# Expert weights read as one 16 KB run per partition, with transposes that step through columns to match

## The chip, the cores and the metric

One core of one Trainium2 chip runs the whole program. The metric is the device time of one execution in microseconds (us): 1321.85 us for the kernel before, the median of three runs. The program is one inference step: 256 prompt tokens and 8 decode tokens go through a 2-layer decoder trunk, all in float32.

## The reference, cut to what matters

Layer 0 mixes tokens by dilated window attention, layer 1 by a pooling mixer. Each layer ends in a mixture of experts, and only that stage is touched here. For every token two of 16 experts are chosen, and each chosen expert computes a gated two-layer network of width 512 on the normalised token of width 1024:

```python
def experts(args):
    ub, gb = args                               # tokens (n, 1024), gates (n, 16)
    a = jnp.einsum('td,edf->tef', ub, wg)       # wg: w_gate (16, 1024, 512)
    c = jnp.einsum('td,edf->tef', ub, wu)       # wu: w_up   (16, 1024, 512)
    hh = jax.nn.silu(a) * c * gb[:, :, None]
    return jnp.einsum('tef,efd->td', hh, wd)    # wd: w_down (16, 512, 1024)
```

A sum over the 1024 (or 512) input rows of a weight matrix may be taken in any order, as long as the rows of the weights and the columns of the token are split in the same way.

## The kernel before

The work before the experts fills the first 618 us of the profile: a projection to queries, keys and values (L1018), decode attention, prompt attention by heads (L1076 to L1110), the output projection (L1129), a norm and the router (L1132 to L1160). Layer 1 has a shorter front part, the pooling mixer, between about 920 and 1010 us.

**The expert stage.** The 16 experts of a layer are taken in 8 pairs (`all_rounds`, L297). A pair has one round, or more where an expert has over 64 tokens (`CAP`); in this profile each pair has one, so there are 16 rounds over both layers. A round on TensorE (`one_round`, L1165) goes like this:

1. Gather (L1174): two groups of three accumulating products pick the 128 token slots of the pair out of `u_tok`, columns 0 to 511 into `bank[0]` and columns 512 to 1023 into `bank[1]`. VectorE copies the first to `u_rows` (L923, semaphore `rows_dve`), ScalarE the second (L704, `rows_act`).
2. Transposes (L1177 to L1182): four 128 x 128 blocks of the first half of `u_rows` into `bank[4]` once `rows_dve` is there, then four of the second half into `bank[5]` once `rows_act` is there. Each increments `slots_turned` after its four; VectorE copies `bank[4]` (L925) and ScalarE `bank[5]` (L706) to `u_slots`. Block k of `u_slots` holds columns 128k to 128k+127 of the tokens, one per partition.
3. Three small products for the way back (L1184), then a wait for both copies.
4. Gate and up products (L1196, called in L1199 and L1200): 32 instructions each, two experts side by side in 64 columns of the array. ScalarE makes the silu, VectorE the product `hid_rows` (L928).
5. Four transposes of `hid_rows` (L1203), copied to `hid` by VectorE (L930).
6. Down products (L1207, again L1196), 64 instructions in two halves, and eight products that spread the result back to the tokens (L1214), added to `hT` by VectorE (L933).

**The weights.** Six slots of 2 MB on chip (`slot`, L123; `SLOTS`, L273) hold gate, up and down weights of the two experts of a pair, one slot each. SyncE (SP) loads them from DRAM: `expert` (L386) is one load of 2 MB on 128 partitions. With the rearrangement `(k p) f -> p k f` (L270 to L272) partition p of a gate or up matrix holds rows p, 128+p, ..., 896+p: eight runs of 2 KB that lie 256 KB apart in DRAM. For down it is four runs of 4 KB, 512 KB apart. `next_pair` (from L416) loads the next pair: the two gate loads once the gate products of this round are done (`gates_done`), then one 1 MB piece of a cache that is moved from DRAM to DRAM (`move`, L331), the two up loads after `ups_done`, and the two down loads after both halves of the down products (`y_half`). Each loads into the slot that has just come free, so the load of a kind of weights has almost a whole round until its use. The semaphores `ring_full` tell TensorE that a slot is full (`weights_there`, L1166).

All of these loads go through SP's own DMA queue, in order with 168 cache moves in all (8 batches of 21 pieces). Twenty-three moves stand in that queue right behind the last loads for the first two pairs of layer 0, ahead of the loads of the first `next_pair`; thirty more stand between the layers.

Of the kernel before, what the change touches and what calls it, by code (L numbers as in the profile page):

```python
# [12 lines left out]
P = 128  # L13
# [30 lines left out]
def build(nc, x_prompt, x_sample, cache_w128, cache_w512, cache_w2048, state_pool, w_qkv, q_norm,  # L44
# [7 lines left out]
    KT = D // P  # L52
# [7 lines left out]
    FT = w_gate.shape[3] // P  # L60
# [24 lines left out]
    with ExitStack() as ctx:  # L85
# [13 lines left out]
        ident = sb("ident", [P, P])  # L99
# [32 lines left out]
        def cut(start, shape, region=scratch):  # L132
# [6 lines left out]
            if len(shape) > 1:  # L139
# [41 lines left out]
        u_rows = y_pair  # L181
# [9 lines left out]
        hid_rows = cut(8208, (FT * P,))  # L191
# [16 lines left out]
        bank = [ctx.enter_context(nc.psum_tensor(f"bank{n}", [P, 512], F32)) for n in range(8)]  # L208
# [35 lines left out]
        rows_dve, rows_act, slots_turned = sem("rows_dve"), sem("rows_act"), sem("slots_turned")  # L244
# [22 lines left out]
        k_strided = [c[0].rearrange("b (s d) w h e -> b w s d (h e)", d=d)[:, 0, :, 0, :] for c, d in zip(caches, DILATIONS)]  # L267
        v_strided = [c[0].rearrange("(x b) (s d) w h e -> x w s b d (h e)", b=HALF, d=d)[:, 1, :, :, 0, :]
                     for c, d in zip(caches, DILATIONS)]
        expert_w = (w_gate.rearrange("l e (k p) f -> (l e) p k f", p=P),  # L270
                    w_up.rearrange("l e (k p) f -> (l e) p k f", p=P),
                    w_down.rearrange("l e (k p) f -> (l e) p k f", p=P))  # L272
        SLOTS = ((2, 3, 4), (5, 0, 1))  # L273
        FIRST_USES = (RING_WO + 1, RING_WO + 1, RING_WO, 0, 0, 0)


        def norm_sums(pe, n):
            pe.wait_ge(squares_ready, n + 1)
# [708 lines left out]
        def _(pe):  # L987
# [12 lines left out]
            for g in range(G):  # L1000
                last = mm(bank[4 + g][0:H, 0:BV], tab[:, g * H:(g + 1) * H], bucket_p[0:NB + 1, g, :], start=True, stop=True)
# [5 lines left out]
            with pe.Fori(0, G) as g:  # L1007
                for s in range(NZ + 3):
                    if s < NZ:
# [6 lines left out]
                        at = s % TPC * P  # L1016
                        for k in range(KT):
                            last = mm(z_bank[s % 4][:, 0:T], w[:, k, at:at + P], uT[:, k, :], start=(k == 0), stop=(k == KT - 1))  # L1018
                        last.then_inc(z_ready, 1)
                    if 1 <= s <= NQK:  # L1020
                        n = s - 1
# [4 lines left out]
                    if s >= 3:  # L1026
                        n = s - 3
# [12 lines left out]
            for g in range(G):  # L1040
                at = g * (P + 1)
# [123 lines left out]
            def one_round(q, p, layer):  # L1165
                def weights_there(s):  # L1166
                    pe.wait_ge(ring_full[s], p * 16 + 16 * (layer * NP + FIRST_USES[s] + 1))


                pe.wait_ge(pick_ready, q + 1)  # L1170
                sizes = (P, P, NS)
                for a in range(2):
                    for b in range(3):
                        last = mm(bank[a][:, :], pick[0:sizes[b], b, :], u_tok[0:sizes[b], b, a * 512:(a + 1) * 512],  # L1174
                                  start=(b == 0), stop=(b == 2))
                    last.then_inc(gathered, 1)
                for a, copied in enumerate((rows_dve, rows_act)):  # L1177
                    pe.wait_ge(copied, q + 1)
                    for k in range(4):
                        at = (4 * a + k) * P  # L1180
                        last = nc.tensor.transpose(bank[4 + a][:, k * P:(k + 1) * P], u_rows[:, at:at + P], ident[:])
                    last.then_inc(slots_turned, 1)  # L1182
                for b in range(3):
                    last = mm(bank[6][:, b * P:b * P + sizes[b]], pick_gate[0:sizes[b], b, :], ident[0:sizes[b], 0:sizes[b]],  # L1184
                              start=True, stop=True)
                last.then_inc(place_made, 1)
                pe.wait_ge(slots_dve, q + 1)
                pe.wait_ge(slots_act, q + 1)

                def both_experts(out, lhs, w, k_tiles, columns):  # L1190
                    for e in range(2):
                        weights_there(SLOTS[e][w])
                    for k in range(k_tiles):
                        for e in range(2):
                            rows = slice(e * CAP, (e + 1) * CAP)
                            last = mm(out[rows, :], lhs[:, k, rows], weights[e][w][:, k, columns], start=(k == 0), stop=(k == k_tiles - 1))  # L1196
                    return last

                both_experts(bank[2], u_slots, 0, KT, slice(0, FT * P)).then_inc(gates_done, 1)  # L1199
                both_experts(bank[3], u_slots, 1, KT, slice(0, FT * P)).then_inc(ups_done, 1)  # L1200
                pe.wait_ge(hid_rows_ready, q + 1)
                for f in range(FT):
                    last = nc.tensor.transpose(bank[0][:, f * P:(f + 1) * P], hid_rows[:, f * P:(f + 1) * P], ident[:])  # L1203
                last.then_inc(hid_turned, 1)
                pe.wait_ge(hid_ready, q + 1)
                for a in range(2):
                    both_experts(bank[4 + a], hid, 2, FT, slice(a * 512, (a + 1) * 512)).then_inc(y_half, 1)  # L1207
                pe.wait_ge(place_ready, q + 1)
                for m in range(KT):
                    if m % 4 == 0:  # L1210
                        pe.wait_ge(y_copied, q * 2 + (m // 4 + 1))
                    if m >= 4:
                        pe.wait_ge(spread_added, q * KT + (m - 3))
                    mm(spread_bank[m % 4][:, 0:T], y_pair[:, m * P:(m + 1) * P], place, start=True, stop=True).then_inc(spread, 1)  # L1214
# [32 lines left out]
            for b in range(3):  # L1247
                n = P if b < 2 else NS
# [71 lines left out]
```

## Time and profile before

| what | value |
|---|---|
| median of 3 runs | 1321.85 us (1315.8 to 1324.28) |
| the profiled execution | 1312.74 us |
| its span, from the first to the last instruction | 1311.0 us (1.74 us lie around it) |
| TensorE (PE) busy | 1100.4 us, 84% of the span |
| VectorE, ScalarE, GpSimd busy | 436.1, 227.9, 223.8 us |
| moved by DMA | 462.63 MB in 132562 packets, 353 GB/s on average |
| time of the packets of SP's and the other engines' hardware queue, share of 16 DMA engines | 91.9% |
| mean granted clock of TensorE | 0.931 |

The profile is one execution. Busy shares are over the whole span; where a stage has its own limit, the chain of waits and the windows of that stage tell it. A TensorE weight load (PEld) loads the stationary operand of the product that follows it, and overlaps the products before it. In a transpose the block that is turned is the stationary operand: in the last transposes of the kernel (L1250), where a block has 8 columns, the trace shows the weight load with 128x8 and the product with 128x128.

### The profile page before, as it was taken

The numbers are of one execution on the slowest core, as the hardware profiler recorded it, in microseconds if no ns is written. First come the engines' busy times: TensorE is split into PE (matmuls) and PEld (weight loads), VectorE is DVE, ScalarE is ACT, GpSimd is POOL, SyncE is SP. The second block draws the span as 40 slices with busy tenths as digits, with TensorE's granted clock in tenths as the row PEclk, the third lists the DMA queues.
The fourth block names the chain that finished last, engine by engine and source line by source line (L and its number), as shares of the span: only waits on it lengthen the run. The fifth ranks groups of instructions, "written<-read, shape, count | busy, mean of one in ns | idle before, by whom it ended". The sixth has DMA issues, their size and how long they took to land.

```text
span 1311.0 us, 15085 instructions
## 1 busy us (share of the span) xinstructions
PE 1100.4 (84%) x4961; PEld 659.9 (50%) x4962; DVE 436.1 (33%) x837; ACT 227.9 (17%) x508; POOL 223.8 (17%) x466
## 2 busy tenths in 40 slices
PE   0799899989959899973979999999464999999998
PEld 0488778877832588862323333333352333333333
DVE  0354845745750266213101111111733101111112
ACT  0122122112210144111111111111101111111110
POOL 0001421420430122002222211220002222222100
PEclk9899999999977799975989999999775999999999
DMA  9898899999879998899999999999999999999998
GB/s 320 289 329 328 335 352 396 369 354 387 317 263 365 385 344 300 325 321 334 308 401 398 399 378 369 370 371 370 395 327 331 344 385 382 365 375 379 388 370 296
DMA packets 132562, 462.63 MB, mean 353 GB/s; under 512 B 12112, under 2 KB 20192, under 8 KB 129808
## 3 DMA queue, kind: packets, MB, share of 16 engines
q1 hardware_dynamic: 118768, 440.29, 91.9%
q0 software_dynamic: 5536, 18.88, 3.9%
q10 hardware_dynamic: 8232, 3.13, 1.0%
q8 instruction: 14, 0.23, 0.1%
q14 instruction: 12, 0.10, 0.0%
HBM read 455.19 MB, written 183.41 MB: 487 GB/s over the span
## 4 chain that ended last, share of the span: by engine, by line
PE 53%; DVE 8%; issue 4%; DMA 3%; ACT 2%; SPq 2%; POOL 1%; ACTq 1%; POOLq 0%; DVEq 0%
PE bank L1196 24%; PE bank L1174 7%; PE bank L1214 4%; PE bank L1129 2%; PE bank L1061 2%; DMA ring_lo<-in_w_up_dram 2%; PE bank L1108 1%; PE bank L1138 1%; PE bank L280 1%; PE bank L1068 1%; PE bank L1088 1%; PE bank L1096 1%; PE bank L1184 1%; SPq L331 1%; SPq L386 1%
## 5 line engine op out<-in xcount | busy, mean ns | idle before, releaser
L1196 PE MATMUL bank<-ring_lo,scratch 128*64 128x512 f32 x1024 | 340.1, 599 | 9.1 <-DMA ring_lo<-in_w_up_dram 4.5
L1018 PE MATMUL bank<-uT,ring_lo 128*128 128x264 f32 x1152 | 273.3, 392 | 8.6 <-DVE uT L293 6.0
L1018 PEld LDWEIGHTS bank<-uT,ring_lo 128*128 128x128 f32 x1152 | 217.7, 193 | 48.4 <-issue 9.5
L1196 PE MATMUL bank<-region_a,scratch 128*64 128x512 f32 x512 | 228.3, 599 | 12.5 <-DVE scratch L930 12.5
L1196 PEld LDWEIGHTS bank<-ring_lo,scratch 128*64 128x64 f32 x1024 | 106.1, 138 | 148.2 <-issue 141.3
L1174 PE MATMUL bank<-scratch 128*128 128x512 f32 (+1 forms) x192 | 99.4, 645 | 40.4 <-POOL scratch L556 24.9
L760 DVE RECIPROCAL scratch<-scratch 128x264 f32<-128x264 f32 x48 | 86.5, 1802 | 108.8 <-ACT scratch L612 108.8
L1196 PEld LDWEIGHTS bank<-region_a,scratch 128*64 128x64 f32 x512 | 67.9, 137 | 80.3 <-issue 64.0
L933 DVE TENSOR_TENSOR hT<-bank,hT 128x264 f32<-128x264 f32 x128 | 55.4, 433 | 126.5 <-PE bank L1214 125.1
L928 DVE TENSOR_TENSOR scratch<-bank,scratch 128x512 f32<-128x512 f32 x16 | 11.1, 692 | 250.4 <-PE bank L1196 250.4
L1174 PEld LDWEIGHTS bank<-scratch 128*128 128x128 f32 (+1 forms) x192 | 32.1, 192 | 100.5 <-issue 75.5
L539 POOL TENSOR_TENSOR small<-epsc 128x1 f32<-128x1 f32 x65 | 13.0, 200 | 364.6 <-PE bank L1184 349.9
L713 ACT ACTIVATE scratch<-bank 128x512 f32<-128x512 f32 x32 | 19.1, 597 | 247.4 <-PE bank L1196 247.4
L1214 PE MATMUL bank<-scratch 128*128 128x264 f32 x256 | 61.2, 392 | 0.0
L476 POOL COPY region_a<-scratch 128x264 f32<-128x264 f32 x48 | 24.4, 509 | 214.8 <-DVE scratch L761 214.4
L1214 PEld LDWEIGHTS bank<-scratch 128*128 128x128 f32 x256 | 47.3, 190 | 20.3 <-issue 13.0
L554 POOL TENSOR_SCALAR scratch<-slot_no,scratch 128x64 f32<-128x64 f32 (+1 forms) x96 | 56.2, 586 | 0.7 <-issue 0.3
L771 DVE TENSOR_TENSOR ring_lo<-ring_lo,scratch 128x1024 f32<-128x1024 f32 x24 | 42.4, 1765 | 12.7 <-POOL scratch L468 12.2
L606 ACT ACTIVATE scratch<-bank 128x264 f32<-128x264 f32 x48 | 18.7, 391 | 155.0 <-PE bank L1018 155.0
L543 POOL COPY scratch<-scratch 128x6 f32 x16 | 3.1, 191 | 240.8 <-issue 240.8
L556 POOL TENSOR_SCALAR scratch<-slot_no,scratch 128x64 f32<-128x64 f32 (+1 forms) x96 | 42.1, 439 | 0.0
L468 POOL PARTITION_BROADCAST scratch<-scratch x24 | 33.0, 1376 | 39.5 <-DVE scratch L772 19.1
(219 smaller groups left out, 1163.2 us busy)
## 6 DMA issues: line engine op xcount, KB each, us to landing
out_dram<-in_cache_kv_w_dram SPq DMA_DIRECT2D x128, 1023.5 KB, 17.2
ring_lo<-in_w_up_dram SPq DMA_DIRECT2D x32, 2048.0 KB, 17.1
ring_lo<-in_w_qkv_dram SPq DMA_DIRECT2D x18, 2048.0 KB, 13.5
ring_lo<-in_w_gate_dram SPq DMA_DIRECT2D x16, 2048.0 KB, 10.3
region_a<-in_w_down_dram SPq DMA_DIRECT2D x16, 2048.0 KB, 17.6
region_a<-in_w_gate_dram SPq DMA_DIRECT2D x16, 2048.0 KB, 15.0
ring_lo<-in_w_down_dram SPq DMA_DIRECT2D x16, 2048.0 KB, 18.9
out_dram<-in_cache_kv_w_dram SPq DMA_DIRECT2D x32, 1022.0 KB, 32.2
```

The costliest lines, as they stand in the source:

```text
L468: nc.gpsimd.partition_broadcast(q_rep[b % 2][:, :], q_row[at:at + 1, b % 3, :], channels=P).then_inc(q_spread, 1)
L554: nc.gpsimd.tensor_scalar(pick_gate[0:n, b, at], slot_no[0:n, :], pair_at[0:n, 0, b, e:e + 1], pair_at[0:n, 1, b, e:e + 1], ALU.is_equal, ...
L556: last = nc.gpsimd.tensor_scalar(pick[0:n, b, at], slot_no[0:n, :], pair_at[0:n, 0, b, e:e + 1], None, ALU.is_equal)
L760: chain(vec.reciprocal(zri[:, n % 2, :], zr[:, n % 2, :]))
L771: chain(vec.tensor_tensor(k_tile, k_tile, q_rep[b % 2][:, :], ALU.mult))
L933: vec.tensor_tensor(hT[:, m, :], spread_bank[m % 4][:, 0:T], hT[:, m, :], ALU.add).then_inc(spread_added, 1)
L1018: last = mm(z_bank[s % 4][:, 0:T], w[:, k, at:at + P], uT[:, k, :], start=(k == 0), stop=(k == KT - 1))
L1061: last = mm(bank[3 + a][rows, :], p_masked[:, b % 2, g, rows], slot(g)[:, at:at + 512], start=(half == 0 and g == 0 and b % 2 == 0), stop= ...
L1129: last = mm(bank[m % 2][:, 0:T], w[:, f % 4, m * P:(m + 1) * P], oT[:, f, :], start=(f == 0), stop=(f == KT - 1))
L1174: last = mm(bank[a][:, :], pick[0:sizes[b], b, :], u_tok[0:sizes[b], b, a * 512:(a + 1) * 512], start=(b == 0), stop=(b == 2))
L1196: last = mm(out[rows, :], lhs[:, k, rows], weights[e][w][:, k, columns], start=(k == 0), stop=(k == k_tiles - 1))
L1214: mm(spread_bank[m % 4][:, 0:T], y_pair[:, m * P:(m + 1) * P], place, start=True, stop=True).then_inc(spread, 1)
```

## The change

The weights are split over the partitions the other way. Partition p of a gate or up matrix now holds rows 8p to 8p+7, which are one run of 16 KB in DRAM, and of a down matrix rows 4p to 4p+3, also 16 KB. To match, the transposes take every 8th column of `u_rows` (block k has columns k, k+8, ..., k+1016) and every 4th of `hid_rows`. Each of the first four blocks now needs columns of both halves of `u_rows`, so both copies are awaited before the first transpose. The counts of instructions and semaphores stay as they were.

```diff
-        expert_w = (w_gate.rearrange("l e (k p) f -> (l e) p k f", p=P),
-                    w_up.rearrange("l e (k p) f -> (l e) p k f", p=P),
-                    w_down.rearrange("l e (k p) f -> (l e) p k f", p=P))
+        expert_w = (w_gate.rearrange("l e (p k) f -> (l e) p k f", p=P),
+                    w_up.rearrange("l e (p k) f -> (l e) p k f", p=P),
+                    w_down.rearrange("l e (p k) f -> (l e) p k f", p=P))
...
+        def by_weight_row(v, n):
+            return v.rearrange("t (p k) -> t k p", k=n)
...
-                for a, copied in enumerate((rows_dve, rows_act)):
-                    pe.wait_ge(copied, q + 1)
+                pe.wait_ge(rows_dve, q + 1)
+                pe.wait_ge(rows_act, q + 1)
+                for a in range(2):
                     for k in range(4):
-                        at = (4 * a + k) * P
-                        last = nc.tensor.transpose(bank[4 + a][:, k * P:(k + 1) * P], u_rows[:, at:at + P], ident[:])
+                        last = nc.tensor.transpose(bank[4 + a][:, k * P:(k + 1) * P], by_weight_row(u_rows, KT)[:, 4 * a + k, :], ident[:])
                     last.then_inc(slots_turned, 1)
...
                 for f in range(FT):
-                    last = nc.tensor.transpose(bank[0][:, f * P:(f + 1) * P], hid_rows[:, f * P:(f + 1) * P], ident[:])
+                    last = nc.tensor.transpose(bank[0][:, f * P:(f + 1) * P], by_weight_row(hid_rows, FT)[:, f, :], ident[:])
                 last.then_inc(hid_turned, 1)
```

## Rows read from the trace of the kernel before

**Rows 1.** The page: span, granted clock and DMA share in slices, chain's lines
```profile
span 1311.0 us, 15085 instructions
...
PEclk9899999999977799975989999999775999999999
DMA  9898899999879998899999999999999999999998
...
PE bank L1196 24%; PE bank L1174 7%; PE bank L1214 4%; PE bank L1129 2%; PE bank L1061 2%; DMA ring_lo<-in_w_up_dram 2%; PE bank L1108 1%; PE bank L1138 1%; PE bank L280 1%; PE bank L1068 1%; PE bank L1088 1%; PE bank L1096 1%; PE bank L1184 1%; SPq L331 1%; SPq L386 1%
```

**Rows 2.** Chain of waits through one round of layer 0: start us, us, what
```profile
738.70 6.01 PE bank L1174 x12
...
744.73 0.61 ACT scratch L704
...
745.38 0.66 PE bank L1181 x4
...
747.01 13.97 PE bank L1196 x64
...
761.82 0.67 PE bank L1203 x4
...
763.26 7.09 PE bank L1196 x32
770.35 3.76 PE bank L1214 x16
...
775.22 1.12 PE bank L1174 x2
```

**Rows 3.** The same chain, gathers of the second and last round of layer 1
```profile
1049.11 6.01 PE bank L1174 x12
...
1268.16 6.01 PE bank L1174 x12
```

**Rows 4.** Waits of PE from 600 to 740 us: total us, times, longest
```profile
PE bank L1196 <- DMA ring_lo<-in_w_up_dram: 4.5, 1, 4.5
...
PE bank L1196 <- DMA region_a<-in_w_gate_dram: 1.4, 1, 1.4
```

**Rows 5.** Timeline of SP and PE around the first two rounds of layer 0
```profile
567.84 15.05 SPq L331 DMA_DIRECT2D out_dram<-in_cache_kv_w_dram  x23
...
657.04 5.14 SPq L386 DMA_DIRECT2D ring_lo<-in_w_up_dram  x2
...
679.16 8.78 PE L1196 MATMUL bank<-ring_lo,scratch 128*64 128x512 f32 x32 [4.50 <-DMA ring_lo<-in_w_up_dram]
```

**Rows 6.** Windows in one round: engines' busy us, then granted clock, DMA share, GB/s
```profile
738.00:746.00 8.00, 7.20 (x22) 2.98 (x23) 1.43 (x3) 0.60 (x1) 0.00 (x0) 1.00 1.05 391
746.00:754.00 8.00, 7.79 (x41) 3.09 (x41) 0.01 (x1) 2.27 (x3) 6.70 (x16) 1.00 1.03 410
754.00:755.00 1.00, 1.00 (x8) 0.37 (x6) 0.00 (x0) 0.60 (x1) 0.00 (x0) 1.00 0.71 283
755.00:756.00 1.00, 1.00 (x6) 0.30 (x4) 0.00 (x0) 0.00 (x0) 0.39 (x3) 1.00 0.40 145
```

**Rows 7.** Timeline of PE's weight loads in that round: start us, us of the group
```profile
745.38 0.42 PEld L1181 LDWEIGHTS bank<-ident,scratch 128*128 128x128 f32 x4 [0.34 <-ACT scratch L704]
...
745.76 0.53 PEld L1184 LDWEIGHTS bank<-ident,scratch 128*128 128x128 f32 x4
```

**Rows 8.** Weight loads by form (busy us, mean ns), and one group at half clock
```profile
L1138 PEld LDWEIGHTS bank<-wr,uT 128*128 128x128 f32 x64 | 13.9, 330 | 12.5 <-DVE uT L293 12.4
L1181 PEld LDWEIGHTS bank<-ident,scratch 128*128 128x128 f32 x128 | 13.4, 141 | 17.5 <-issue 12.1 <-ACT scratch L704 5.4
...
L1184 PEld LDWEIGHTS bank<-ident,scratch 128*128 128x128 f32 x64 | 8.4, 192 | 0.0
...
580.57 3.60 PE L1138 MATMUL bank<-wr,uT 128*128 128x20 f32 x16 [5.77 <-DVE uT L293]
```

**Rows 9.** The page's count of DMA packets by size
```profile
DMA packets 132562, 462.63 MB, mean 353 GB/s; under 512 B 12112, under 2 KB 20192, under 8 KB 129808
```

## The prediction

> **What bounds the kernel now.** I read the page first: TensorE and the DMA engines both look full, with DMA at nine tenths or more in nearly every slice [rows 1]. A change of DMA layout therefore looks as if it could buy time, and the question is which of the two ends last in the stage that is touched. The chain of waits answers it: its largest item by far is L1196, the expert products, with 24% of the span, and loads of weights (w_up) have 2% [rows 1]. I then followed the chain through one round [rows 2]. It runs from the gather at 738.70 to the next gather at 775.22, 36.52 us, and every link is TensorE, a copy that TensorE waits for, or an issue gap: gather 6.01, the copy L704 0.61, transposes, gate and up products 13.97, transposes L1203, down products 7.09, spreading 3.76. No load is in it. In layer 1 the six rounds from 1049.11 to 1268.16 take 219.05, or 36.51 each [rows 3]. So a steady round is bound by TensorE.
>
> The DMA is close behind. In the same round the up weights pass at 391 GB/s and the down weights at 410 GB/s with a share of 1.03 to 1.05; the queue runs dry only around 754 to 756 (shares 0.71 and 0.40, so about 0.29 + 0.60 = 0.9 us idle) [rows 6]. It has about one microsecond to spare in 36.5.
>
> One place in the expert stage does wait for weights. In the second round of layer 0 TensorE waits 1.4 us for a gate load and 4.5 us for an up load [rows 4]. The up loads were issued at 657.04 and used at 679.16, 22.1 us later [rows 5], though 4.19 MB at 391 GB/s take 10.7 us: the rest is the queue's backlog, which began with the 23 cache moves issued from 567.84 [rows 5]. After that wait the 32 up products took 8.78 us [rows 5] where 32 take 7.09 in a steady round [rows 2].
>
> **The change part by part.**
>
> *Loads.* 64 gate and up loads of 1024 packets and 32 down loads of 512 packets become 96 loads of 128 packets, so 81,920 packets become 12,288 and the page's 132562 [rows 9] would be 62,930. Long runs are not cut: 132562 - 129808 = 2754 packets have 8 KB or more [rows 9], and the 168 moves with 16 runs of 64 KB each make 2688 of them. The price per packet follows from the two sizes that the round has. Per engine (a sixteenth), 2 KB at 24.4 GB/s is 83.8 ns and 4 KB at 25.6 GB/s is 159.8 ns [rows 6]; so 2 KB cost 76.0 ns and a packet 7.8 ns. An estimate from these for 16 KB is 8 x 76.0 + 7.8 = 616 ns, or 425 GB/s. A round's weights would take 29.6 us instead of 21.5 + 10.2 = 31.7. In steady rounds that is worth nothing, since the chain has no load: the DMA's 0.9 us of idle time becomes some 3 us.
>
> It pays at the one wait. Ahead of and with the late up loads stand two gate loads: 8.39 MB, 21.5 us at 391, 19.7 at 425, so 1.7 us earlier. The last up and down load before the moves give 0.4 + 0.2 more if the queue is never dry in between. I take 2.0 us between 1.7 and 2.3. TensorE's own delays before that point (below) do not count: even in the dear case below they would bring it there about as early as the weights.
>
> *The common wait.* Before, four transposes start during ScalarE's copy, and after it only four are left: weight loads from 745.38, and L1184's begin at 745.76 [rows 7], 0.38 us for four. Now all eight stand behind the copy. The first four lose their cover: +0.38 us per round. Behind them in TensorE's queue stand the three small products and the gate products; ScalarE's copy L706 comes later by as much, and so does everything of the round.
>
> *Reading with a step.* The block that is turned is the stationary operand, so the weight load reads with a step of 32 bytes (`u_rows`) or 16 bytes (`hid_rows`). No row of this kernel has such a load, so I bound it. Below: nothing; no gain is possible, the same elements are read. Four transposes now take (0.42 - 0.14)/3 = 0.093 us from load to load with loads of 141 ns [rows 7, 8]. A first neighbour is L1184, an ordinary float32 product whose load takes 192 ns [rows 8]: there four go at (0.53 - 0.19)/3 = 0.113 us [rows 7], since a load runs under the product before it. A far one is L1138 at half clock: loads of 330 ns [rows 8], 16 in 3.60 us, 0.225 each [rows 8], bound by the load because the products have only 20 columns.
>
> I take the neighbour, a load of 192 ns, because it is the nearest row in which a load of the same 128 x 128 block is slower at full clock. Then the eight transposes cost 8 x 0.113 + 0.05 (first load longer) - 0.38 = 0.57 us more, with the common wait in it, and the four of L1203 4 x 0.02 + 0.05 = 0.13: 0.70 us per round. With free steps it is 0.38. At the far bound: 8 x 0.225 + 0.19 - 0.38 = 1.61, and 4 x 0.132 + 0.19 = 0.72, so 2.33.
>
> The Trainium skill's page "SBUF — State Buffer", section "Door 1: The DMA port swizzle (why `[64,N]` ≈ `[32,N]`)", speaks against this change: memory lines have 16 bytes, at least two reads per line are needed for full rate, and each read that goes to a new line pays. With steps of 16 and 32 bytes in float32 every element is on a new line. No run here shows it yet; at half the rate the load would be about the neighbour's and the sum as below, and the page gives no other figure.
>
> *Sum.* Sixteen rounds pay, but what TensorE loses in the first round and in the second before its up products is swallowed by the wait for the up loads. That leaves 14 x 0.70 + 0.13 = 9.9 us, less 2.0: +7.9. On the profiled execution of 1312.74 (span 1311.0 and 1.74 around it) this makes 1320.6. The median of the runs is 9.1 us above that execution; I add the 7.9 to the median: 1329.8, +0.6%. About 1%, 13.2 us, is what a measurement of this kernel can tell from no change.
>
> **The rivals.**
>
> *Steps are free.* The load hides under the product before it. 14 x 0.38 - 2.0 = +3.3: 1325.2. For it speaks that even 192 ns loads are nearly hidden [rows 7].
>
> *Steps are dear (slower).* The weight load becomes what TensorE waits for, at L1181 and L1203. It decides once a load takes more than about 210 ns, twice the pace of now; at L1138's pace it is 14 x 2.33 + 0.72 - 2.0 = +31.3: 1353. For it: nothing in the trace shows what a step does. Against: a load has 0.11 us of cover in every transpose.
>
> *The queue catches up (faster).* If the loads gain more than I think, or wait less behind the moves, all of the second round's loss goes: 4.5 + 1.4 us of waits and about 1.7 us of slow up products. Then -7.6 + 16 x 0.38 = -1.5 with free steps: 1320. It can't be much more, as only this one place waits for weights.
>
> *The 16 KB runs are slower (slower).* Sixteen engines then read far apart runs at once, and the weights need 31.7 + 0.9 + 0.7 = 33.3 us per round or more to matter: 12.58 MB in that time is 378 GB/s. Below it the rounds wait for loads; at 350 GB/s, 36.0 us, each is 2.7 us longer again: 1330 + 14 x 2.7 = 1368. Against it: going from 2 to 4 KB made loads faster [rows 6].
>
> *The runs are not joined.* If a load still goes as 2 KB and 4 KB packets, the 2.0 us go: 1331.8.
>
> **How the numbers follow.** Neighbour's load, 1329.8, with the runs joined or not: 0.35 (its own range 1326 to 1334). Free steps: 0.33. Dear steps: 0.17. The queue catches up: 0.08. Slower runs: 0.07. The likeliest gives 1329.8. The range goes from 1318, just under the case in which the queue catches up, to 1350, into the dear steps; slower runs and the dearest steps, some 0.15, stay out. Slower by over 1% (above 1335.1) are slower runs, dear steps and a little of the first case: 0.26. Faster by over 1% (below 1308.6) has no case that reaches it, and I leave 0.04 for the second round varying. The rest, 0.70, is within 1%.
>
> **What would show it.** Packets fall to about 62,930. Weights pass at about 425 GB/s, and the DMA has some 3 us idle per round. In a steady round all eight weight loads of L1181 follow ScalarE's copy. Their mean is about 190 ns (141 if steps are free, over 210 if dear), and the round takes 37.2 us (36.9; 38.8). The up products of the second round start some 2 us earlier. I am wrong if a load appears in the chain of a steady round, or if a round grows by over a microsecond.

## The result, and the profile after

The changed kernel takes 1333.38 us (median of four runs, 1331.33 to 1336.19) against 1322.86 us for the kernel before, timed beside it (four runs, 1315.80 to 1324.28). The ratio is 1.0089, with a 95% interval from 1.0061 to 1.0116: 10.5 us slower, and within 1%. The forecast was 1329.8.

The profiled execution took 1331.33 us. Most of its functions stand four lines lower than before: the gather is L1178, the first transposes L1185, the small products L1188, the expert products L1200, the last transposes L1207, the spreading L1218, and `hid_rows` is made in L932. From the page of the changed kernel, span, granted clock and DMA share in 40 slices, and packets:

```profile
span 1329.6 us, 15101 instructions
...
PEclk9899899989967699976999999999666999999999
DMA  9899799999879989899999888988999888888996
...
DMA packets 62930, 462.63 MB, mean 348 GB/s; under 512 B 12112, under 2 KB 20192, under 8 KB 47888
```

The packets have more than halved, exactly to the forecast 62,930, so the runs are joined. In the expert rounds, where the slices showed 9 nearly throughout [rows 1], there are now 8s. The DMA has become freer, and the program slower.

The chain of waits through the round that answers to [rows 2], in the changed kernel: start in us, us, what.

```profile
740.24 6.01 PE bank L1178 x12
...
746.27 0.61 ACT scratch L708
746.88 0.14 issue
747.02 1.13 PE bank L1185 x8
...
749.12 13.97 PE bank L1200 x64
763.09 0.03 issue
...
763.93 0.76 PE bank L1207 x4
...
765.46 7.09 PE bank L1200 x32
772.55 3.76 PE bank L1218 x16
...
777.38 3.03 PE bank L1178 x6
```

From gather to gather this is 37.14 us, where it was 36.52 [rows 2]; 37.2 was forecast. As before, no load is in the chain. From the start of the gather to the first gate product it takes 749.12 - 740.24 = 8.88 us (8.31 in [rows 2]): +0.57, all behind ScalarE's copy L708. There all eight transposes now stand in the chain with 1.13 us, where four stood with 0.66, and the issue gap ahead of them is 0.14 us instead of 0.04. From the end of the up products to the first down product it takes 765.46 - 763.09 = 2.37 us, 0.09 more than the 2.28 in [rows 2]. Below I call this stretch the pause: in it TensorE does only the four transposes of L1207. It is these that grew, from 0.67 us for the four [rows 2] to 0.76; the rest of the pause, in which TensorE stands, is 1.61 us in both kernels.

TensorE's weight loads of the two groups of transposes in the changed kernel, grouped by line and shape: line, form, count, then busy us and mean ns of one, and the idle time before.

```profile
L1185 PEld LDWEIGHTS bank<-ident,scratch 128*128 128x128 f32 x128 | 15.5, 194 | 25.2 <-issue 25.2
...
L1207 PEld LDWEIGHTS bank<-ident,scratch 128*128 128x128 f32 x64 | 8.9, 209 | 27.8 <-DVE scratch L932 27.8
```

Both were 141 ns before [rows 8]; 192 was forecast. The timeline of weight loads (start, us of the whole group) gives their pace:

```profile
746.99 0.97 PEld L1185 LDWEIGHTS bank<-ident,scratch 128*128 128x128 f32 x8 [1.58 <-issue]
```

From one load to the next it is (0.97 - 0.19)/7 = 0.111 us, where 0.113 was forecast.

The weights. Windows of the same round in the changed kernel (busy us of PE, PEld, DVE, ACT and POOL, then granted clock, DMA share, GB/s):

```profile
738.00:746.00 8.00, 6.93 (x18) 2.60 (x16) 2.30 (x5) 0.50 (x1) 0.00 (x0) 1.00 1.01 430
746.00:752.00 6.00, 5.01 (x29) 2.80 (x30) 0.69 (x1) 2.87 (x4) 2.96 (x7) 1.00 1.01 431
753.00:755.00 2.00, 2.00 (x12) 0.74 (x10) 0.00 (x0) 0.00 (x0) 2.00 (x5) 1.00 0.10 41
755.00:757.00 2.00, 2.00 (x12) 0.70 (x10) 0.00 (x0) 0.60 (x1) 0.71 (x4) 1.00 0.00 0
```

The weights pass at 430 GB/s, where up weights had 391 and down weights 410 [rows 6] and 425 was forecast. In the four microseconds from 753 the queue is idle for 1.8 + 2.0 = 3.8 us; before it was 0.9 us in the round. That time is not used, since TensorE sets the round.

The waits of PE from 600 to 745 us in the changed kernel (in all, times, longest), where the one gain was expected:

```profile
PE bank L1200 <- DMA ring_lo<-in_w_up_dram: 2.7, 1, 2.7
...
PE bank L1200 <- DMA ring_lo<-in_w_down_dram: 1.2, 1, 1.2
```

Before, it was 4.5 us for up and 1.4 for gate [rows 4]. The up products of the second round start 681.31 - 622.32 = 58.99 us after the first gather, where it was 679.16 - 618.00 = 61.16: 2.2 us earlier. 2.0 was forecast.

That agreement is of one profile. In a second profile of the changed kernel (its second measurement, under "The pause filled") they start only 682.07 - 621.31 = 60.76 us after the first gather, 0.4 us earlier than before. Its wait in the same stretch, and the chain's line of these products:

```profile
PE bank L1200 <- DMA ring_lo<-in_w_up_dram: 4.1, 1, 4.1
...
682.07 8.81 PE bank L1200 x32
```

Over all twelve profiles of this document it is 61.2 to 62.9 us in the six with the old layout of the gate and up weights, and 57.5 to 60.8 in the six with the new one, 2.8 us less on average. So the gain is there, but a single profile cannot give its size.

So far the size of each part is about as forecast. What was not forecast is in other rounds. The chain of the changed kernel in the fourth round of layer 0, and a window in it:

```profile
837.44 0.70 DVE scratch L932
...
838.19 0.76 PE bank L1207 x4
...
839.72 8.78 PE bank L1200 x32
```

```profile
820.00:838.00 18.00, 16.34 (x80) 6.37 (x78) 1.25 (x2) 3.46 (x5) 7.24 (x19) 1.00 0.74 297
840.00:844.00 4.00, 4.00 (x12) 1.12 (x10) 0.00 (x0) 0.00 (x0) 0.00 (x0) 0.57 1.18 508
```

The same 32 down products take 8.78 instead of 7.09 us. TensorE ran the up products at the full 2.4 GHz (granted clock 1.00). Then came the pause, and in the first four microseconds of the down products the granted clock is 0.57 on average, so for most of that time it stood at the lower level of 1.2 GHz. I call this a fall. It costs 8.78 - 7.09 = 1.69 us. The changed kernel's chain has three, at 839.72, 1047.50 and 1160.89, in the 14 rounds that count (the last six of layer 0 and the eight of layer 1). In the chain before, the down products of all 14 take 7.09 us. (In the changed kernel the first round of layer 0 has one more, at 648.95; the wait for the up loads that comes behind it swallows it.)

### The profile page after: what moved, and what is told of

Its sections match the earlier page's. It is cut to its first block, busy times and chain, and to the rows that moved or that the text cites. A ratio compares the mean times of both kernels' runs of the same rounds, so it can differ in the third digit from the quotient of the medians.

```text
span 1329.6 us, 15101 instructions
## 1 busy us (share of the span) xinstructions
PE 1114.1 (84%) x4961; PEld 672.3 (51%) x4962; DVE 436.3 (33%) x837; ACT 228.0 (17%) x508; POOL 222.8 (17%) x466
## 2 busy tenths in 40 slices
DMA packets 62930, 462.63 MB, mean 348 GB/s; under 512 B 12112, under 2 KB 20192, under 8 KB 47888
## 4 chain that ended last, share of the span: by engine, by line
PE 69%; DVE 9%; issue 5%; DMA 3%; ACT 2%; POOL 1%; ACTq 1%; DVEq 0%; POOLq 0%; SPq 0%
PE bank L1200 25%; PE bank L1022 13%; PE bank L1178 7%; PE bank L1218 4%; DMA ring_lo<-in_w_down_dram 2%; PE bank L1133 2%; PE bank L1065 2%; DVE ring_lo L775 1%; PE bank L1092 1%; PE bank L284 1%; PE bank L1185 1%; PE bank L1112 1%; PE bank L1100 1%; PE bank L1142 1%; PE bank L1072 1%
## 5 line engine op out<-in xcount | busy, mean ns | idle before, releaser
L1200 PE MATMUL bank<-ring_lo,scratch 128*64 128x512 f32 x1024 | 343.5, 601 | 6.2 <-issue 3.5
L1022 PE MATMUL bank<-uT,ring_lo 128*128 128x264 f32 x1152 | 276.9, 395 | 8.5 <-DVE uT L297 6.0
L1200 PE MATMUL bank<-region_a,scratch 128*64 128x512 f32 x512 | 233.3, 610 | 12.9 <-DVE scratch L934 11.8
L1200 PEld LDWEIGHTS bank<-ring_lo,scratch 128*64 128x64 f32 x1024 | 106.9, 138 | 142.6 <-issue 139.0
L1178 PE MATMUL bank<-scratch 128*128 128x512 f32 (+1 forms) x192 | 99.2, 644 | 40.5 <-POOL scratch L560 24.8
L1200 PEld LDWEIGHTS bank<-region_a,scratch 128*64 128x64 f32 x512 | 69.0, 140 | 84.7 <-issue 68.7
L932 DVE TENSOR_TENSOR scratch<-bank,scratch 128x512 f32<-128x512 f32 x16 | 11.1, 692 | 239.1 <-PE bank L1200 239.1
L1178 PEld LDWEIGHTS bank<-scratch 128*128 128x128 f32 (+1 forms) x192 | 32.2, 194 | 100.3 <-issue 75.2
L1218 PE MATMUL bank<-scratch 128*128 128x264 f32 x256 | 61.2, 392 | 0.0
L1218 PEld LDWEIGHTS bank<-scratch 128*128 128x128 f32 x256 | 47.3, 190 | 20.3 <-issue 13.0
## 6 DMA issues: line engine op xcount, KB each, us to landing
ring_lo<-in_w_qkv_dram SPq DMA_DIRECT2D x18, 2048.0 KB, 13.7
region_a<-in_w_down_dram SPq DMA_DIRECT2D x16, 2048.0 KB, 13.6
```

## The experiments

The theory behind the forecast: the common wait and the slower stepped weight load make every round longer, and the new layout earns 2 us at one place. The rivals to be told apart: the layout itself costs something; the steps cost more than the weight load shows; the falls are a cost of their own, which comes from the pause. All times are medians; ratios are against the kernel before on the same chip.

### The common wait alone

The kernel before, with both copies awaited ahead of the first transpose:

```diff
-                for a, copied in enumerate((rows_dve, rows_act)):
-                    pe.wait_ge(copied, q + 1)
+                pe.wait_ge(rows_dve, q + 1)
+                pe.wait_ge(rows_act, q + 1)
+                for a in range(2):
```

> The kernel before with the two waits ahead of all eight transposes; rows and layout as before. Theory (the transposes cost it): loads of weights stay at 141 ns, a steady round goes from 36.52 to 36.9 us (+0.38), in all 14 x 0.38 = +5 us over the kernel before. Rival 1 (the new layout of the weights costs it, the transposes nothing): 36.5 us per round and no change in all. Rival 2 (TensorE's clock falls more often once a gap in front of its work is longer): besides the 0.38 some rounds have a stretch of products at the lower clock, about 1.7 us each.

Measured: 1324.53 us (12 runs) against 1321.42 (19 runs), ratio 1.0021 (0.9997 to 1.0044). The chain of waits in its round:

```profile
755.47 0.61 ACT scratch L704
756.08 0.14 issue
756.21 1.06 PE bank L1182 x8
```

Its round takes 786.46 - 749.44 = 37.02 us, 0.50 more than before. Of this, 1.06 - 0.66 = 0.40 are the four uncovered transposes (0.38 forecast) and 0.10 is the longer issue gap, which the forecast did not have. In that gap the trace shows an instruction that the kernel before has not: one of the two waits is carried out by an instruction of its own, once per round. The view of line L1178, the wait for `rows_act`, in this run (PEldq is TensorE's sequencer; count, then ns least, median, most):

```profile
L1178 PEldq EVENT_SEMAPHORE  x16: 51/51/51, 636.0 to 1291.2; - x16
```

In the kernel before, the first transpose of each half carries its one wait itself. So the program's calls are as many as before, but the chip runs 16 instructions more, in the changed kernel too (15101 against 15085 [rows 1]). Fourteen times 0.50 is 7.0 us, just above the interval (up to 5.8 us); 14 x 0.38 = 5.3 lies in it. Its pause is 2.28 us as before, and no steady round has a fall.

### The layout alone

New layout of all three weights, transposes as before (blocks side by side, two waits). Instead of stepping, the columns are put in order where `u_tok` is written, once per layer, and where `hid_rows` is written, once per round:

```diff
+        expert_w = (w_gate.rearrange("l e (p k) f -> (l e) p k f", p=P),
+                    w_up.rearrange("l e (p k) f -> (l e) p k f", p=P),
+                    w_down.rearrange("l e (p k) f -> (l e) p k f", p=P))
...
-                    vec.tensor_copy(u_tok[0:n, b, 0:D // 2], bank[2 * b][0:n, :]).then_inc(u_tok_dve, 1)
+                    vec.tensor_copy(u_tok[0:n, b, :].rearrange("t (k j a) -> t j a k", k=KT, j=KT)[:, 0:4],
+                                    bank[2 * b][0:n, :].rearrange("t (j a k) -> t j a k", j=4, k=KT)).then_inc(u_tok_dve, 1)
...
-                vec.tensor_tensor(hid_rows, bank[3][:, :], silu, ALU.mult).then_inc(hid_rows_ready, 1)
+                vec.tensor_tensor(hid_rows.rearrange("t (k p) -> t p k", k=FT), bank[3].rearrange("t (p k) -> t p k", k=FT),
+                                  silu.rearrange("t (p k) -> t p k", k=FT), ALU.mult).then_inc(hid_rows_ready, 1)
```

> The new layout of the weights with transposes that read without a step and with the old waits: the columns are permuted where u_tok (six copies per layer) and hid_rows are written. Theory: weight loads of 141 ns, a steady round of 36.5 us, weights at 425 GB/s, about 2 to 3 us less than the kernel before, all of it in the first two rounds of layer 0. If VectorE or ScalarE write slower with a step, hid_rows shows it with more than 0.69 us. Rival 1: about 10 us more than the kernel before, with loads of weights in the chain of rounds. Rival 2: no stretch at the lower clock in a steady round.

Measured: 1331.48 us (8 runs), ratio 1.0074 (1.0045 to 1.0102). This looks as if the layout cost 10 us. The chain of two of its rounds:

```profile
728.23 1.04 DVE scratch L930
...
730.75 7.09 PE bank L1199 x32
...
765.11 1.04 DVE scratch L930
...
767.63 8.71 PE bank L1199 x32
```

The weight loads of its transposes are back at 141 ns. But VectorE takes 1.04 us for `hid_rows` where it took 0.70, and that stands in the chain: the pause is 2.62 us and a round without a fall 36.85. And four of its 14 steady rounds have a fall. By the sum, 14 x 0.33 - 2.2 = +2.4 without them, and four times some 1.65 more make +9.0, against +10.1 measured. So this run did not separate the layout from my way of undoing the steps; the two below did.

### The steps alone

Old layout, but common wait and stepped transposes as in the change; `u_tok` and `hid_rows` are written so that the stepped blocks hold the old columns:

```diff
+                vec.tensor_tensor(hid_rows.rearrange("t (p k) -> t k p", k=FT), bank[3].rearrange("t (k p) -> t k p", k=FT),
+                                  silu.rearrange("t (k p) -> t k p", k=FT), ALU.mult).then_inc(hid_rows_ready, 1)
...
+                        last = nc.tensor.transpose(bank[4 + a][:, k * P:(k + 1) * P], by_weight_row(u_rows, KT)[:, 4 * a + k, :], ident[:])
...
+                    last = nc.tensor.transpose(bank[0][:, f * P:(f + 1) * P], by_weight_row(hid_rows, FT)[:, f, :], ident[:])
```

> The old layout of the weights with the stepped transposes and the common wait: u_tok and hid_rows are written so that the steps give the old blocks. Theory: weight loads of about 194 ns (step of 8) and 212 ns (step of 4), a steady round of 37.1 us, in all 14 x 0.6 = +8 to +9 us over the kernel before, that is 2 to 3 us more in the first two rounds of layer 0 than the changed kernel. Rival 1: no change against the kernel before. Rival 2: as the theory, and stretches at the lower clock as in the changed kernel, +2 to +6 us more.

Measured: 1335.15 us (6 runs), ratio 1.0101 (1.0069 to 1.0132). TensorE's weight loads of its transposes, by line and shape, from 690 to 900 us:

```profile
L1188 PEld LDWEIGHTS bank<-ident,scratch 128*128 128x128 f32 x40 | 4.8, 193 | 7.9 <-issue 7.9
...
L1210 PEld LDWEIGHTS bank<-ident,scratch 128*128 128x128 f32 x24 | 3.4, 210 | 12.6 <-DVE scratch L934 12.6
```

With 2 KB runs the loads take 193 and 210 ns, as in the changed kernel, so it is the step, and not how the weights arrive, that makes them slower. Its round takes 37.50 us, of which 0.37 are again the stepped write of `hid_rows` (1.07 us), and the pause is 2.74. Fourteen times 0.98 is 13.7 us, and the one fall adds 8.66 - 7.09 = 1.6; measured are 13.7 (9.1 to 17.4), more than the 8 to 9 that were expected. A fall in the second round of layer 0 (8.76 us, at 696.36), behind the wait for the up loads, adds 1.7 to the sum, which is then 17.0, near the upper end. One thing does not fit what follows: with the longest pause of all this run has one fall only in its 14 steady rounds, at 1051.53 in the first round of layer 1.

### A ladder of steps

Behind the last transposes of the kernel before, twelve transposes each that read `region_a` with a step of 1, 2, 3, 4, 6, 8, 16 and 32 floats, then ordinary products of the same size with step 1 and 8 in the stationary or the moving operand (eight each, which are 16 instructions in the trace). There is one run of it, for its profile:

```diff
+            for n in range(12):
+                nc.tensor.transpose(bank[6][:, 0:P], region_a[:, 0:6 * P:6], ident[:])
...
+            for n in range(8):
+                mm(bank[6][:, 0:P], region_a[:, 0:8 * P:8], ident[:], start=True, stop=True)
```

> The kernel before with extra work on TensorE behind its last transposes, into a bank that nothing reads: 12 transposes each with steps of 1, 2, 3, 4, 6, 8, 16 and 32 columns, then 8 ordinary products with a step of 1 or 8 in the stationary or in the moving operand. Theory (each element on a new memory line costs a slower load, and no more than that): 141 ns up to a step of 2, 190 to 215 ns from a step of 4 on, flat to 32; pace 0.10 and 0.12 us per transpose. Rival: the load grows with the step, so that 32 costs far more than 4. The ordinary product, whose load of 192 ns is slower already, would not change with a step of 8.

Measured: the weight loads by line and shape from 1300 us on. L1254 to L1268 are the transposes in the order of the steps above, L1270 and L1274 the ordinary products with step 1 and 8 in the stationary operand.

```profile
L1274 PEld LDWEIGHTS bank<-ident,region_a 128*128 128x128 f32 x16 | 3.9, 334 | 0.0
...
L1270 PEld LDWEIGHTS bank<-ident,region_a 128*128 128x128 f32 x16 | 1.9, 192 | 0.0
...
L1262 PEld LDWEIGHTS bank<-ident,region_a 128*128 128x128 f32 x12 | 1.7, 237 | 0.0
...
L1260 PEld LDWEIGHTS bank<-ident,region_a 128*128 128x128 f32 x12 | 1.5, 209 | 0.0
...
L1256 PEld LDWEIGHTS bank<-ident,region_a 128*128 128x128 f32 x12 | 1.5, 208 | 0.0
...
L1264 PEld LDWEIGHTS bank<-ident,region_a 128*128 128x128 f32 x12 | 1.4, 194 | 0.0
...
L1268 PEld LDWEIGHTS bank<-ident,region_a 128*128 128x128 f32 x12 | 1.4, 196 | 0.0
L1254 PEld LDWEIGHTS bank<-ident,region_a 128*128 128x128 f32 x12 | 1.3, 140 | 0.0
```

A transpose's load goes from 140 ns to 208 with a step of 2 already, where 141 was expected; 4 has 209, 6 has 237, and 8 and 32 have 194 and 196. An ordinary product, for which no change was expected, pays far more: its load goes from 192 to 334 ns and its pace from (1.87 - 0.19)/15 = 0.112 us to (3.88 - 0.33)/15 = 0.237 (1.87 and 3.88 us are the two groups in the timeline). The dear case of the forecast, 0.225 us per load, is thus what an ordinary product pays, and a transpose does not.

### The pause filled

The changed kernel with two more products per round, whose results nobody reads, behind the up products and behind the transposes of `hid_rows`; they lie in the pause and lengthen the round by only 0.05 us (below):

```diff
                 both_experts(bank[3], u_slots, 1, KT, slice(0, FT * P)).then_inc(ups_done, 1)
+                mm(bank[5][:, 0:448], ident[:], u_tok[:, 0, 0:448], start=True, stop=True)
...
                 last.then_inc(hid_turned, 1)
+                mm(bank[5][:, 0:448], ident[:], u_tok[:, 0, 0:448], start=True, stop=True)
```

> The changed kernel with two extra float32 products of 448 columns per round, into a bank that the down products overwrite: one while TensorE waits for hid_rows, one while it waits for hid. They add work that the reference doesn't have. Clock theory 1 (the clock falls in the down products because TensorE stood too long before them, 2.37 us in the changed kernel, 2.28 before): no down products at 8.8 us in a steady round, mean granted clock about 0.93, 3 to 6 us less than the changed kernel. Clock theory 2 (the new layout of the weights makes the clock fall, by another way): three or four rounds keep down products at 8.8 us, and the time stays.

Measured: 1327.13 us (12 runs) against 1322.56 (23 runs), ratio 1.0035 (1.0022 to 1.0047). The changed kernel again, on the same chip:

> The changed kernel once more, beside the others on the same chip: 1333 us, 10 to 12 us over the kernel before; mean granted clock 0.916 to 0.922; in the profile three or four rounds with down products at 8.8 us.

Measured: 1332.60 us (6 runs), ratio 1.0080 (1.0058 to 1.0103), with four falls, in other rounds than in the first profile but for one (730.44, 880.87, 1047.81, 1198.23). The chain of the filled kernel:

```profile
752.81 13.95 PE bank L1200 x64
766.76 0.95 PE bank L1205 x2
767.71 0.66 PE bank L1208 x4
768.37 0.75 PE bank L1210 x2
...
769.15 7.09 PE bank L1200 x32
```

L1205 and L1210 are the added products. From up to down products it still takes 2.39 us, and the round 37.19 where it was 37.14, but all of the 14 rounds have their down products at 7.09 us. More work made the kernel 5.5 us faster; four falls of 1.69 us are 6.8.

### A longer pause in the kernel before

The kernel before, with `hid_rows` written, and its two sources read, in a stepped order. The values and their places stay the same; VectorE gets slower, and neither weights nor transposes change:

```diff
-                vec.tensor_tensor(hid_rows, bank[3][:, :], silu, ALU.mult).then_inc(hid_rows_ready, 1)
+                vec.tensor_tensor(hid_rows.rearrange("t (k p) -> t p k", k=FT), bank[3].rearrange("t (k p) -> t p k", k=FT),
+                                  silu.rearrange("t (k p) -> t p k", k=FT), ALU.mult).then_inc(hid_rows_ready, 1)
```

> The kernel before, old layout and plain transposes, with hid_rows written by VectorE in the order of a step of 128 columns, which takes about 1.03 us in place of 0.69: the pause of TensorE between the up and the down products grows from 2.28 to about 2.6 us, as in the run with the layout alone. A steady round takes 36.9 us, +4.9 us in all. Clock theory 1: besides, down products at 8.8 us in some three to five rounds, mean clock 0.918, +10 to +12 us in all. Clock theory 2: no such rounds, mean clock 0.924 or more, +5 us.

Measured: 1337.90 us (4 runs), ratio 1.0122 (1.0104 to 1.0141). Its chain:

```profile
770.91 1.05 DVE scratch L928
...
773.45 7.09 PE bank L1197 x32
...
807.79 1.05 DVE scratch L928
...
810.32 8.78 PE bank L1197 x32
```

The pause is 2.62 us, and six of 14 rounds have a fall, with the old layout, plain transposes and two waits. A round without one takes 36.88. The sum is 14 x 0.36 + 6 x 1.69 = 15.2 us, and a seventh fall, in the second round of layer 0 (8.67 us), adds 1.6; measured are 15.3 (13.8 to 18.6), and 10 to 12 were expected. A delay of 0.36 us per round costs three times its own length here.

### The new layout for gate and up only

As in the layout alone, but the down weights and `hid_rows` stay as before, so that nothing is added to a round:

```diff
-        expert_w = (w_gate.rearrange("l e (k p) f -> (l e) p k f", p=P),
-                    w_up.rearrange("l e (k p) f -> (l e) p k f", p=P),
+        expert_w = (w_gate.rearrange("l e (p k) f -> (l e) p k f", p=P),
+                    w_up.rearrange("l e (p k) f -> (l e) p k f", p=P),
```

> The new layout for the gate and up weights alone (16 KB runs), the down weights in the old one; the columns are permuted where u_tok is written, all transposes read plainly with the old waits, and hid_rows is written as before. A steady round stays at 36.5 us and the pause before the down products at 2.28. Clock theory 1: no down products at 8.8 us in a steady round, mean clock 0.924 or more; with the earlier weights in the first rounds of layer 0, 1 to 3 us less than the kernel before. Clock theory 2: some rounds with 8.8 us, 3 us or more slower than the kernel before.

Measured: 1319.09 us (12 runs), ratio 0.9975 (0.9958 to 0.9991): 3.5 us faster than before. Its round takes 779.15 - 742.65 = 36.50 us, the pause 2.28, and no steady round has a fall. So the layout of these weights costs nothing. It earns 3.5 us (1.2 to 5.6), where 2.0 was forecast.

The pause was then filled in this kernel and in the kernel before:

> New layout for the gate and up weights alone, with the two extra products per round that fill TensorE's pause before the down products (work that the reference doesn't have). If a pause of 2.28 us never makes the clock fall, filling it gains nothing: within 2 us of the kernel with the gate and up layout alone (1319 us, 3 us under the kernel before), mean clock as there. If the clock also falls now and then at 2.28 us, or starts a layer sooner at the higher level, 2 to 5 us less.

> The kernel before with the same two extra products per round. It separates what the filling does to the changed kernel (5.5 us less than without) from what it does anywhere: with a pause of 2.28 us and no falls in steady rounds, no change within 2 us; if the filling helps or costs by another way, as much here as in the changed kernel.

Measured against 1317.02 us (23 runs): 1315.54 (12 runs), ratio 0.9991 (0.9972 to 1.0009), and 1317.81 (12 runs), ratio 1.0003 (0.9987 to 1.0019). The second is the control: where the pause is 2.28 us there are no falls to remove, and filling it brings nothing. The first is 1.5 us faster than the kernel before (3.7 faster to 1.2 slower), where the same kernel without filling was 3.5 faster (1.2 to 5.6): no gain either.

## Why the prediction was nearly right, point by point

| step of the prediction | forecast | the runs |
|---|---|---|
| a steady round is bound by TensorE, DMA has no part in it | 36.52 us, 0.9 us idle | no load in any steady round's chain; 3.8 us idle of DMA unused |
| packets; rate of the weights | 62,930; 425 GB/s | 62,930; 430 GB/s |
| gain at the late up loads | 2.0 us | 2.2 and 0.4 us in two profiles; 3.5 (1.2 to 5.6) by the gate and up layout alone |
| common wait, per round | 0.38 us | 0.50 (alone) |
| step in the first eight transposes | 0.57 - 0.38 = 0.19 us | 0.57 - 0.50 = 0.07 |
| step in the four of `hid_rows` | 0.13 us | 0.09 |
| a round | 37.2 us | 37.14 in layer 0, 37.20 on average in layer 1 |
| the clock in the rounds | not in the sum | 3 to 4 falls of 1.69 us |

*The mechanism* was right: the change speeds up an engine that doesn't set the round, and pays for it with work on the one that does.

*The split* of the 0.57 us was wrong though its sum was right. The common wait is dearer by the 0.10 us of issue gap in which the added wait instruction stands. The stepped load is cheaper: eight transposes take 1.13 us with it and 1.06 without, so 194 ns is nearly hidden under the product before it. That the two errors cancelled was luck.

*The point at which steps turn dear*, "more than about 210 ns", does not show as a point. In the timeline of the ladder twelve loads take 1.34, 1.44, 1.53 and 1.72 us for loads of 140, 194, 209 and 237 ns, which is 0.109, 0.114, 0.120 and 0.135 us from load to load: the pace rises little by little, on both sides of 210 ns, and stays far from the dear 0.225.

*What failed* is a step that the prediction did not take: it priced the 0.13 us between up and down products as 0.13 us, and no more (0.09 were measured). It listed granted clock in the slices [rows 1] and saw 8.78 us for 32 up products after a wait [rows 5], yet took the clock in steady rounds as given. With the forecast's own terms as measured, 14 x 0.62 - 2.2 = +6.5 us; with three or four falls +11.6 or +13.3. The two measurements of the changed kernel say +10.5 (8.1 to 15.3) and +10.0 (7.7 to 13.6), the filled one, where they are gone, +4.6 (2.9 to 6.2). The forecast of +7.9 is 2 to 3 us short for the kernel that was made, and 3 us too much for the one without falls. So its own terms came out somewhat too dear, the falls, at some 5 to 7 us, were left out, and that the number came so near is in part luck.

*The two profiles* differ by 18.6 us in their spans, more than the medians. In the expert rounds it is 11.4 us: -3.4 in the first two, +5.5 in the other six of layer 0, +9.3 in layer 1. The other 7.2 lie in code that did not change: 4.3 ahead of the first gather, 2.9 between the layers. Such parts differ from profile to profile: over the twelve, the first gather starts at 618.0 to 627.5 us, and the first gather of layer 1 follows the last of layer 0 by 125.6 to 129.7. This may be why sums over rounds miss the medians by a few us, as for the common wait (7.0 against 3.1) and the filled pause. The profiled execution of before was a quick one, 9.1 us under its median, as the prediction had said.

*How far the falls are settled.* Shown: a longer pause alone brings them (old layout, 2.62 us, six falls), work in the pause takes them away, and with 2.28 us there are none in the steady rounds of four profiles without filling (before, common wait alone, ladder, gate and up only). That it is the change's 0.09 us that tips the balance is argued from these and was not isolated: the steps of `hid_rows` alone were not run, nor those of `u_rows` alone. As TensorE stands 1.61 us in the pause before and after, its standing time alone does not tell the two apart. And the pause is not the whole condition, since the steps alone, with 2.74 us, had one fall. Why, and why the falls hit some rounds and not others, stays open. The falls are counted in one profile of each kernel, two of the changed one. The mean granted clock of an execution does not count them: the profile of gate and up only has 0.921 without a fall in the steady rounds, the second one of the changed kernel 0.922 with four.

*The rivals.* Free steps: no, 194 ns instead of 141, though of the 0.62 us per round only 0.07 + 0.09 are the steps. Dear steps: no, the round grew by 0.62 and not by 2.33 us. The queue catches up: in part, as the wait for up weights went from 4.5 to 2.7 us with a new one of 1.2 for down, and in the second profile only to 4.1. Slower 16 KB runs: no, the fastest of the three sizes. Runs not joined: no.

## What to carry to other kernels

Before a transfer is made faster, look whether any load is in the chain of the stage; here only the start of one layer had one, and the layout earned 3.5 us (1.2 to 5.6) where nothing was added to a round. Put a permutation where it is paid once per layer (as `u_tok` is written: 0.25% faster than before), not into every round on the engine that sets its length. And price a pause of TensorE that grows by a tenth or a few tenths of a microsecond between two full stretches by what happens to the granted clock behind it, in a trace of the changed kernel: in one kernel 0.36 us per round became 1.1, in another 0.46 us brought one fall in 14 rounds.

## What the runs showed of the hardware

- A stepped read slows the weight load of a float32 transpose from a step of two floats on (140 to 208 ns) and not much more after that (237 at 6, 194 to 196 at 8, 16 and 32). The Trainium skill, page "SBUF — State Buffer", section "Door 1: The DMA port swizzle (why `[64,N]` ≈ `[32,N]`)", puts the free stride at 4 floats, one 16-byte line; for these loads the measurement says otherwise, and decides.
- An instruction of an ordinary float32 product of 128x128 with a step of 8 goes at 0.237 us instead of 0.112 if the step is in the stationary operand, and with a step in the moving one 16 take 3.9 us instead of 2.0 (ladder).
- VectorE's product of 128x512 floats takes 1.04 us instead of 0.70 when it writes `hid_rows` with a step of 512 bytes (layout alone), and 1.07 with 16 (steps alone).
- Runs of 2, 4 and 16 KB passed at 391, 410 and 430 GB/s. SP also issues the loads quicker: in this timeline of SP in the changed kernel a 2 MB load takes 0.33 us and two 1.07, where two took 5.14 [rows 5]. The packets alone do not make the difference: a gate load of 1024 packets in the kernel before, issued at 754.28 when the queue was running dry [rows 6], took 0.38 us.

```profile
646.58 1.07 SPq L390 DMA_DIRECT2D ring_lo<-in_w_up_dram  x2
657.77 0.33 SPq L390 DMA_DIRECT2D region_a<-in_w_down_dram  x1
```
